# A block kernel's first section: both column halves per k tile, high weight parts leading

### What does this kernel compute?

```python
def rmsnorm(x, g):
    x32 = x.astype(jnp.float32)
    y = x32 * lax.rsqrt(jnp.mean(x32 * x32, axis=-1, keepdims=True) + EPS)
    return y.astype(x.dtype) * g
...
    xn = rmsnorm(x, norm_mix)
    z = xn @ w_in                       # (256 x 1024) @ (1024 x 8192): conv B, C, X; Q, K, V; gates A, B
    branch_a = (bg * causal_dwconv(cg * xa, conv_a_w)) @ w_out_a
    qh = rmsnorm(heads(q), q_norm)
    kh = rmsnorm(heads(k), k_norm)
    o = moba_attention(qh, kh, heads(v))          # causal softmax attention at this length
    branch_b = o.transpose(0, 2, 1, 3).reshape(b, s, D_ATTN) @ w_out_b
    merged = jax.nn.sigmoid(ga) * branch_a + jax.nn.sigmoid(gb) * branch_b
    x = x + merged @ w_o
    hn = rmsnorm(x, norm_ffn)
    u = causal_dwconv(hn @ w_up, ffn_conv_w) + ffn_conv_b
    x = x + (jax.nn.silu(gate) * val) @ w_down
```

### Which lines change?

The first section goes through a list `FIRST` of 16 pairs (k tile, half): both halves for k 0, 1 and 2, then half 0 for k 3 to 7, then half 1 for k 3 to 7. All four units are loaded in quarters in that order, with pieces of x between, and the first piece of x is issued by ScalarE's queue. For each pair the products of the high weight part come first, by the high and the low part of x, and that of the low weight part last; each waits for what it needs alone. The squares of x are folded in place by three additions in place of one reduction, and at other places of the ScalarE and VectorE programs. ScalarE waits for `rx` only before it takes the first banks, after the high part of the next unit. There are 11 warm-up matmuls in place of 9.

```diff
@@ -41,9 +41,10 @@
 MASKED = -3.0e38
 UNIT = 2048
 SLOTS = 4
-WARM_UPS = 9
+WARM_UPS = 11
 XT_PARTS = [(0, KT + SEQ), (KT + SEQ, KT + 2 * SEQ)] + [(KT + 2 * i * SEQ, KT + 2 * (i + 1) * SEQ) for i in range(1, 4)]
-QUARTERS = 12
+FIRST = [(k, c) for k in range(3) for c in range(2)] + [(k, c) for c in range(2) for k in range(3, 8)]
+CLOSES = {(3, 0): (1, 1), (7, 0): (2, 1), (3, 1): (3, 1), (7, 1): (4, 1)}
 
 
 SEC_V = 2
@@ -112,7 +113,7 @@
         nm_first = xT_cols[:, 0:KT]
         xT_feat = xT_cols[:, KT:KT + 2048].rearrange("p (k t) -> p k t", k=KT)
         xT_sq = gflat[:, 2048:4096].rearrange("p (k t) -> p k t", k=KT)
-        x_sums = gflat[:, 1024:1024 + SEQ]
+        x_sums = xT_sq[:, 0, :]
         xn_feat = qflat[:, 4096:6144].rearrange("p (k t) -> p k t", k=KT)
         u_feat = qflat[:, 0:2048].rearrange("p (k t) -> p k t", k=KT)
         conv_feat = qflat[:, 2048:4096].rearrange("p (k t) -> p k t", k=KT)
@@ -154,7 +155,7 @@
         gffn_landed, prm_landed = sem("gffn_landed"), sem("prm_landed")
         raw_landed = [sem(f"raw_landed{s}") for s in range(SLOTS)]
 
-        quarter_landed = [raw_landed[q // 4] if q % 4 == 3 else sem(f"quarter_landed{q}") for q in range(QUARTERS)]
+        quarter_landed = {(k, c): raw_landed[2 * c + k // 4] if k % 4 == 3 else sem(f"quarter_landed{k}_{c}") for k, c in FIRST}
         quarter_hi, quarter_lo = sem("quarter_hi"), sem("quarter_lo")
         ffn_landed = [sem(f"ffn_landed{s}") for s in range(SLOTS)]
         out_stored = sem("out_stored")
@@ -166,6 +167,7 @@
         xT_landed = [sem(f"xT_landed{i}") for i in range(len(XT_PARTS))]
         xT_hi, xT_ready = sem("xT_hi"), sem("xT_ready")
         x_squared, x_summed, x_totalled = sem("x_squared"), sem("x_summed"), sem("x_totalled")
+        x_folded = sem("x_folded")
         x_rms_step, x_rms = sem("x_rms_step"), sem("x_rms")
         xn_ready, xn_hi, xn_split = sem("xn_ready"), sem("xn_hi"), sem("xn_split")
         diag_ready, r_broadcast, r_row_ready = sem("diag_ready"), sem("r_broadcast"), sem("r_row_ready")
@@ -191,13 +193,21 @@
         silu_ready, s_product, s_hi, s_ready = sem("silu_ready"), sem("s_product"), sem("s_hi"), sem("s_ready")
         down_ready, out_ready = sem("down_ready"), sem("out_ready")
 
-        def quarter(q):
-
-            return slice(q % 4 * UNIT // 4, (q % 4 + 1) * UNIT // 4)
-
-        def quarter_count(q):
-
-            return q - q // 4 + 1
+        def quarter(part, k, c):
+
+            return part[:, 2 * c + k // 4, k % 4 * (UNIT // 4):(k % 4 + 1) * (UNIT // 4)]
+
+        def quarter_count(k, c):
+
+            at = FIRST.index((k, c))
+            return at + 1 - sum(FIRST.index(q) < at for q in CLOSES)
+
+        def wait_quarter(engine, closed, counted, k, c):
+
+            if (k, c) in CLOSES:
+                engine.wait_ge(closed, CLOSES[k, c][0])
+            else:
+                engine.wait_ge(counted, quarter_count(k, c))
 
         block = ctx.enter_context(nc.Block())
 
@@ -213,25 +223,21 @@
                 for t in range(TT):
                     sp.dma_start(x_tok[:, t, cols], x[t * P:(t + 1) * P, cols]).then_inc(x_landed[t][c], 16)
 
-            def load_quarter(q):
-                sp.dma_start(raw[:, q // 4, quarter(q)], stream[q // 4, :, quarter(q)]).then_inc(quarter_landed[q], 16)
+            def load_quarter(k, c):
+                cols = slice(k % 4 * (UNIT // 4), (k % 4 + 1) * (UNIT // 4))
+                sp.dma_start(quarter(raw, k, c), stream[2 * c + k // 4, :, cols]).then_inc(quarter_landed[k, c], 16)
 
             def load_xT(i):
                 a, b = XT_PARTS[i]
                 sp.dma_start(xT_cols[:, a:b], xT[:, a:b]).then_inc(xT_landed[i], 16)
 
-            load_xT(0)
-            load_quarter(0)
-            load_xT(1)
-            load_quarter(1)
-            for i in range(2, len(XT_PARTS)):
-                load_xT(i)
-                load_quarter(2 * i - 2)
-                load_quarter(2 * i - 1)
-            for q in range(KT, QUARTERS):
-                load_quarter(q)
+            for k, c in FIRST:
+                load_quarter(k, c)
+                if k < 3 and c == 1:
+                    load_xT(k + 1)
+                if (k, c) == (3, 0):
+                    load_xT(4)
             sp.dma_start(prm[:], params).then_inc(prm_landed, 16)
-            sp.dma_start(raw[:, 3, :], stream[3, :, :]).then_inc(raw_landed[3], 16)
 
             with sp.Fori(1, U_FFN // SLOTS) as i:
                 for s in range(SLOTS):
@@ -312,29 +318,31 @@
                 split_ahead(n % SLOTS, n // SLOTS + 1)
 
 
-            def quarter_hi_part(q):
-                act.wait_ge(quarter_landed[q], 16)
-                act.activation(w_hi[:, q // 4, quarter(q)], raw[:, q // 4, quarter(q)],
-                               ACT.Copy).then_inc(hi_ready if q % 4 == 3 else quarter_hi, 1)
+            def quarter_hi_part(k, c):
+                act.wait_ge(quarter_landed[k, c], 16)
+                ins = act.activation(quarter(w_hi, k, c), quarter(raw, k, c), ACT.Copy)
+                if (k, c) in CLOSES:
+                    ins.then_inc(hi_ready, CLOSES[k, c][1])
+                else:
+                    ins.then_inc(quarter_hi, 1)
+
+            act.dma_start(xT_cols[:, 0:XT_PARTS[0][1]], xT[:, 0:XT_PARTS[0][1]]).then_inc(xT_landed[0], 16)
 
             act.wait_ge(half_ready, 1)
             act.activation(mx[:, 0, :], half[:, 0:2], ACT.Copy)
 
-            def xT_hi_part(i):
-                act.wait_ge(xT_landed[i], 16)
-                for k in (i,) if i < 2 else (2 * i - 2, 2 * i - 1):
-                    act.activation(acts[:, 1, k, 0, :], xT_feat[:, k, :], ACT.Copy,
-                                   scale=nm_first[:, k:k + 1]).then_inc(xT_hi, 1)
-
-            for i in range(len(XT_PARTS)):
-                xT_hi_part(i)
-                for q in (i,) if i < 2 else (2 * i - 2, 2 * i - 1):
-                    quarter_hi_part(q)
-            quarter_hi_part(KT)
-            act.activation(xT_sq, xT_feat, ACT.Square).then_inc(x_squared, 1)
-            for q in range(KT + 1, QUARTERS):
-                quarter_hi_part(q)
-            split_hi(3, raw_landed, 16)
+            def xT_hi_part(k):
+                act.wait_ge(xT_landed[k if k < 2 else k // 2 + 1], 16)
+                act.activation(acts[:, 1, k, 0, :], xT_feat[:, k, :], ACT.Copy, scale=nm_first[:, k:k + 1]).then_inc(xT_hi, 1)
+
+            for k, c in FIRST[0:12]:
+                if c == 0:
+                    xT_hi_part(k)
+                if (k, c) == (7, 0):
+                    act.activation(xT_sq, xT_feat, ACT.Square).then_inc(x_squared, 1)
+                quarter_hi_part(k, c)
+            for k, c in FIRST[12:]:
+                quarter_hi_part(k, c)
 
 
             def qkv_section(i, squares):
@@ -347,6 +355,8 @@
                     if s % 2:
                         c = s // 2
                         act.wait_ge(weights_used, i * SLOTS + (s + 1))
+                        if squares and i == 0:
+                            act.wait_ge(x_rms, 1)
                         if not squares and c == 0:
                             act.wait_ge(xn_split, 1)
                         for t in range(TT):
@@ -371,7 +381,6 @@
                 act.activation(qkT[:, u % 2, 1, :], qkT_ps[:, SEQ:2 * SEQ], ACT.Copy,
                                scale=prm[:, PC_KN:PC_KN + 1]).then_inc(qkT_ready, 1)
 
-            act.wait_ge(x_rms, 1)
             qkv_section(0, True)
             act.wait_ge(xn_ready, 1)
             qkv_section(1, True)
@@ -536,14 +545,13 @@
                 dve.tensor_tensor(w_lo[:, slot, :], raw[:, slot, :], w_hi[:, slot, :].bitcast(F32),
                                   ALU.subtract).then_inc(lo_ready, 1)
 
-            def quarter_lo_part(q):
-                if q % 4 == 3:
-                    dve.wait_ge(hi_ready, q // 4 + 1)
+            def quarter_lo_part(k, c):
+                wait_quarter(dve, hi_ready, quarter_hi, k, c)
+                ins = dve.tensor_tensor(quarter(w_lo, k, c), quarter(raw, k, c), quarter(w_hi, k, c).bitcast(F32), ALU.subtract)
+                if (k, c) in CLOSES:
+                    ins.then_inc(lo_ready, CLOSES[k, c][1])
                 else:
-                    dve.wait_ge(quarter_hi, quarter_count(q))
-                dve.tensor_tensor(w_lo[:, q // 4, quarter(q)], raw[:, q // 4, quarter(q)],
-                                  w_hi[:, q // 4, quarter(q)].bitcast(F32), ALU.subtract).then_inc(
-                                      lo_ready if q % 4 == 3 else quarter_lo, 1)
+                    ins.then_inc(quarter_lo, 1)
 
             def broadcast_rms(r, rms, count):
 
@@ -557,23 +565,24 @@
                 dve.tensor_copy(r_row[:], r_ps[which][:, 0:SEQ]).then_inc(r_row_ready, 1)
                 dve.wait_ge(r_row_ready, count)
 
-            def xT_lo_part(i):
-                for k in (i,) if i < 2 else (2 * i - 2, 2 * i - 1):
-                    dve.wait_ge(xT_hi, k + 1)
```

(83 more changed lines are left out.)

### What does the profiler show before the change?

One profiled execution on the slowest core, in us unless ns is written; L12 is line 12 of the kernel. 1 busy time (PEld: TensorE's weight loads), 2 busy tenths in 40 slices (PEclk: granted clock), 3 DMA queues, 4 the chain that ended last, 5 costly groups with the idle time before them and its releaser, 6 DMA issues.

```text
span 464.9 us, 6685 instructions
## 1 busy us (share of the span) xinstructions
PE 458.3 (99%) x2430; PEld 390.6 (84%) x2430; DVE 357.9 (77%) x465; ACT 258.2 (56%) x318; POOL 11.9 (3%) x21
## 2 busy tenths in 40 slices
PE   8899999999999999999999999999999999999997
PEld 7788888888888888888888788888888888888885
DVE  4869674877775579868778578989988888987874
ACT  6767654554553745356455337667655655655631
POOL 1000040000000000000000020000000000000000
PEclk9999999999999999999999999999999999999999
DMA  8966954343435445544776255246655555555002
GB/s 246 394 239 221 354 185 180 104 168 114 158 103 194 168 170 182 181 180 171 275 281 221 92 180 187 85 159 223 250 183 180 180 180 186 180 186 219 41 0 90
DMA packets 14561, 84.76 MB, mean 182 GB/s; under 512 B 1616, under 2 KB 2000, under 8 KB 5072
## 3 DMA queue, kind: packets, MB, share of 16 engines
q1 hardware_dynamic: 14544, 84.53, 51.0%
HBM read 83.47 MB, written 1.05 MB: 182 GB/s over the span
## 4 chain that ended last, share of the span: by engine, by line
PE 93%; DVE 3%; DMA 2%; SPq 1%; ACT 1%; issue 0%
PE bank L869 40%; PE bank L871 20%; PE bank L852 9%; PE bank L854 9%; PE bank L853 9%; DMA raw<-stream 2%; DVE gates L575 1%; SPq L217 1%; PE bank L941 1%; PE bank L950 1%; PE bank L968 1%; DVE qkv L845 1%; PE bank L960 1%; SPq L221 1%; PE bank L952 0%; PE bank L1013 0%
## 5 line engine op out<-in xcount | busy, mean ns | idle before, releaser
L869 PE MATMUL bank<-acts,w_hi 128*128 128x512 f32 (+1 forms) x800 | 285.5, 400 | 0.0
L871 PE MATMUL bank<-acts,w_lo 128*128 128x256 f32 (+1 forms) x800 | 224.6, 281 | 0.0
L536 DVE TENSOR_TENSOR w_lo<-raw,w_hi 128x2048 fp32r<-128x2048 f32 x74 | 169.1, 2289 | 36.2 <-ACT w_hi L304 35.8
L869 PEld LDWEIGHTS bank<-acts,w_hi 128*128 128x128 f32 x800 | 150.4, 188 | 36.6 <-DVE acts L754 0.3
L304 ACT ACTIVATE w_hi<-raw 128x2048 fp32r<-128x2048 f32 x74 | 141.2, 1914 | 25.1 <-PE bank L854 15.0
L871 PEld LDWEIGHTS bank<-acts,w_lo 128*128 128x128 f32 x800 | 151.1, 189 | 0.4
L852 PE MATMUL bank<-w_hi,acts 128*128 128x512 f32 x216 | 86.0, 398 | 2.2 <-DVE w_lo L544 2.1
L853 PE MATMUL bank<-w_lo,acts 128*128 128x512 f32 x216 | 84.8, 393 | 0.0
L854 PE MATMUL bank<-w_hi,acts 128*128 128x512 f32 x216 | 84.8, 393 | 0.0
L852 PEld LDWEIGHTS bank<-w_hi,acts 128*128 128x128 f32 x216 | 40.9, 189 | 12.2 <-DVE w_lo L544 3.2
L854 PEld LDWEIGHTS bank<-w_hi,acts 128*128 128x128 f32 x216 | 41.0, 190 | 9.0
(11 more groups left out here) (102 smaller groups left out, 260.7 us busy)
## 6 DMA issues: line engine op xcount, KB each, us to landing
raw<-stream SPq DMA_DIRECT2D x74, 1024.0 KB, 4.8
raw<-stream SPq DMA_DIRECT2D x12, 256.0 KB, 6.5
x_tok<-x SPq DMA_DIRECT2D x4, 256.0 KB, 5.9
out<-qkv SPq DMA_DIRECT2D x4, 256.0 KB, 2.1
qkv<-xT SPq DMA_DIRECT2D x3, 256.0 KB, 6.0
qkv<-norm_ffn SPq DMA_DIRECT2D x1, 512.0 KB, 6.8
qkv<-xT SPq DMA_DIRECT2D x1, 132.0 KB, 2.3
qkv<-xT SPq DMA_DIRECT2D x1, 128.0 KB, 3.2
```

Of the source, the lines that this page charges most:

```text
L536: dve.tensor_tensor(w_lo[:, slot, :], raw[:, slot, :], w_hi[:, slot, :].bitcast(F32), ALU.subtract).then_inc(lo_ready, 1)
L869: pe.matmul(pair[:, a, :], w_hi[:, slot, tile_cols], both, start=k == 0, stop=False)
L871: last = pe.matmul(cross, w_lo[:, slot, tile_cols], hi, start=False, stop=k == KT - 1)
```

### How long did it take before?

| what | value |
| --- | --- |
| median of 3 runs | 466.48 us (466.41 to 467.63) |
| profiled execution, its own time | 467.0 us |
| its span | 464.9 us |
| PE busy | 458.3 us (99%) |
| DVE busy | 357.9 us (77%) |
| ACT busy | 258.2 us (56%) |
| DMA | mean 182 GB/s |

### What did the forecast say?

TensorE, busy 99% of the span, was taken as the bound. Best case 6.15 + 21.9 + 0.34 = 28.4 us saves 3.4 us, slow stretch unchanged 1.6, likeliest 2.8: 463.7 us, range 462.7 to 465.2.

### Faster or slower?

The edit saved 0.68% of the run time.

The kernel after takes 463.52 us, the median of 6 runs (463.34 to 465.12), against 466.76 us (466.40 to 467.63) of 6 runs before: ratio 0.9932, 95% interval 0.9916 to 0.9948. It is faster by 3.2 us.

What follows compares the result with a forecast made beforehand.

Steps and rivals of the forecast that it cites:

- TensorE's losses in the first section: First section, 5.93 to 31.79 us: slow products 1.75 us, a stand 1.47 us, row totals 0.34 us; savings reach the end almost in full.
- the slow products left as they were: First section, case in which the slow stretch of early products stays unchanged: 1.6 us saved, against 3.4 us at best.
- 1.75 us of slow products: Products from 5.93 to 9.51 us start about 0.43 us apart, eight steps, 1.75 us too long; an unbroken stretch should shorten this.
- 1.47 us of stand: TensorE stands from about 21.35 to 22.82 us, as VectorE's 3.82 us row-sum reduction delays a low part; this should go.
- Eleven warm-ups: Before the first product: 22 instructions at 0.234 us end at 6.15 instead of 5.19 us; the 0.74 us pause vanishes, fast pace sooner.
- The first product: Start of the first section: a leading product needing only high parts is ready when warm-ups end at 6.15 us, 0.2 us later.
- The folds: Row sums on VectorE: three folding additions over 1,792 elements cost about 2.1 us, and the 1.47 us stand should go.
- The next unit: Behind the first section: low part ready at 28.2 us, just before the broadcast ends at 28.8; tight but holds.
- The other side: First section: square ahead of a high part and interleaved loads starve TensorE for over 4 us, 467.5 us; chance of slower 0.02.

### Why was the prediction right, and where its steps were not?

**The time.** Forecast were 463.7 us, 462.7 to 465.2, and faster with 0.87; measured were 463.52 us, 3.2 us less than before. The claim that TensorE's losses in the first section would reach the end in full held: the broadcast that closes the section starts 3.18 us earlier (28.61 against 31.79 us) and the span is 3.2 us shorter.

**The main cause.** The section ends when the later of two paths is through, and the change shortened both. The path that ended last leads through VectorE's row sums and the first low weight part that it makes after them. TensorE can't go on to the later products before that part is ready. Before, it let TensorE go on at 22.82 us with 36 of the 96 products still to do, 8.97 us; after, at 23.32 us with 20 still to do, 5.29 us. That is -3.68 + 0.50 = -3.18 us, the whole gain. Four profiles with the old order show how stiff the stretch is: with and without slow products, with the reduction or the folds, the broadcast came 8.96 to 8.97 us behind that product.

The other path is TensorE's own. In the kernel before, its products would have reached the broadcast at 30.32 us (31.79 - 1.47) without the stand, the 1.47 us in which it waited for that low part. So with the slow products left as they were, a shorter path through VectorE could have given 1.5 us and no more; the prediction had put 1.6 us on that case. In the kernel after, TensorE's own path is 0.3 us shorter than the other: the slow products are gone (1.75 us) and the first product starts 0.31 us earlier.

**What moved the two.** The three folding additions in place of the reduction shorten VectorE's path: alone on the kernel before they gave 465.31 us, ratio 0.9968, 1.5 us. The new place of the sums, behind twelve quarters instead of ten, with a last unit split in quarters too, puts 12 more products ahead of that low part, and the leading high-weight products 4 more. That place alone wasn't tried, so its share is argued from the count of products and not shown. A profile of the kernel before with the folds and 11 warm-ups limits it: TensorE stood only 0.43 us there for the low part behind the sums, so a later place of the sums alone could hardly have given more, although the broadcast started 1.58 us later than in the kernel after (30.19 against 28.61 us). The rest is TensorE's own path, with a first product at 6.30 us in place of 5.62 and short stands behind it. Neither of the two changes that feed TensorE carries that rest by itself. With half 0 wholly ahead of half 1 as before, but the sums in the new place, the kernel took 463.71 us; with the old order of products within a pair, 463.84 us. Both undone together, the last unit whole again, and the first piece of x back on the other queue were not tried.

**The step that failed: slow pace as a term of the sum.** The prediction added 1.75 us of slow products and 1.47 us of stand, as if each were lost by itself and each could be had alone. Counted along TensorE in the kernel after, the sum does close: 1.75 + 1.18 (the stand went from 1.47 to 0.29) + 0.31 for the earlier start are 3.24 us. But the slow products were worth nothing by themselves. With 11 warm-ups alone on the kernel before they were gone (0.34 us or less from start to start where TensorE didn't wait) and the kernel took 466.17 us, ratio 0.9996 (0.9978 to 1.0015), which leaves room for a gain of 1.0 us at most. TensorE came to the same low part earlier and waited for it. Nor was folding enough to turn the fast pace into time: with the folds and 11 warm-ups on the kernel before it took 465.24 us, where the sum of the two terms asked for 463.3. What was missing there is what the prediction had no term for: the sums two quarters later, and products that wait for high parts alone. That these came with the same change, and that the total of 3.2 us then fitted, was in part luck. A pace pays only up to the next wait that something else ends.

The chain before had said so: it went from a load through ScalarE's high part and square, VectorE's low part and the 3.74 us reduction to the product at 22.82 us, and not through TensorE's first products. The prediction read the list of TensorE's losses and not this chain.

**Eleven warm-ups.** The prediction held that an unbroken stretch of 22 warm-up instructions would bring the fast pace sooner. The kernel after did run fast from its first product, but with 9 warm-ups it had only four slow products and took 463.26 us. Nor do 11 assure the fast pace: with half 0 wholly ahead of half 1 the 22 instructions took 5.06 us, and the first four products 1.68 us against 1.05. So the fast first products of the kernel after may be a chance of its one profiled execution. The pause doesn't decide the pace either: on the kernel before with folds and 9 warm-ups, TensorE stood 1.53 us ahead of its first product and the products were fast at once. What differed was the warm-ups themselves: 18 instructions took 3.65 us there and 4.21 us before, so in that execution the fast pace had come in the midst of them.

The Trainium skill, "TensorE: Matmul & The Clock Gate", section "What's actually happening", says that the warm-up is a matter of time and not of a number of matmuls. The traces agree that the number doesn't decide: behind 18 warm-up instructions the first products were 0.43 us apart in one kernel and 0.23 us in another. But the time since the first of them didn't decide it either, as both began at 0.98 us and the pace rose before 4.7 us in one and near 9.3 us in the other. In no pair of kernels here did two more warm-ups move the time.

**The first product.** Said was a start 0.2 us later, at 6.15 us, as the warm-ups would end there. It came 0.3 us earlier, at 5.62 us. The last warm-ups ran fast (22 took 4.80 us, not 5.15), but that is the smaller part: with the reduction put back the 22 took 5.06 us and the first product still started at 5.70. A start is worth something only when TensorE itself is last. With the old order of products it began at 6.59 us and the closing broadcast 0.75 us later than in the kernel after; the two profiled executions were 0.70 us apart (464.23 and 463.53 us), the medians 0.3.

**The folds.** Estimated at 2.1 us, they took 2.40, and one reduction in their place cost 1.3 us (464.80 us), with TensorE standing 1.27 us. That the stand would vanish was nearly right: 0.3 us is left. But the folds alone didn't do it: on the kernel before, TensorE still stood about 1.0 us for that low part with 9 warm-ups, 0.43 us with 11.

**The next unit.** The prediction called it tight: low part ready at 28.2 us, TensorE there at 28.8. It was 28.82 against 29.05. The move of ScalarE's wait is what makes it hold. With the wait put back ahead of the unit's high part the first product of the next section stood 0.99 us and the kernel took 464.68 us, 1.2 us more. So two parts of the change are shown to be needed, the folds and the unit split ahead of the row scale: undoing one alone gave back 1.3 and 1.2 us. These don't add up with the other shares, since they follow each other on one chain.

**The other side.** Starvation by the square ahead of a high part didn't come: the square ran from 16.60 to 18.50 us, and TensorE had products throughout.

### What carries over to other kernels?

When a busy engine has a slow stretch and, later, a wait that another engine ends, the two losses don't add up: follow the chain that ended last back from the wait, and if it leaves the engine there, nothing saved ahead of it counts as long as that wait stays. For such a wait count the work that still lies behind it: moving independent work ahead of it is worth as much as making its chain shorter, up to the point where the engine has no time left before the wait. Beyond that point the two losses must go together, and the slow stretch counts again. And behind each such wait that is moved, look for the next: here 1.2 us would have been lost at the following unit without a third edit.

### What did the runs show of the hardware?

- The reduction of the squares over the k tiles (256 sums of 8 elements, 256 elements apart) took VectorE 3.82 us for 2,048 elements, a subtraction of two tensors of 2,048 elements 2.29 us, and a reduction of 1,024 elements that lie next to each other, in 8 sums of 128 elements (L608), 1.21 us. Per element that is 1.87, 1.12 and 1.18 ns. So it is not reducing as such that is slow here; whether it is the distance of the elements or the short sums isn't shown, as the two reductions differ in both. The Trainium skill, "VectorE: DVE Perf Modes", section "Rules for kernel authors", expects 1x of a reduction, the basic rate of one result per cycle, and advises to consider restructuring it. The reduction of 1.21 us runs at nearly the rate of the subtraction, the one of 3.82 us is well slower, and the advice paid: three folds over 1,792 elements in all took 2.40 us.
- The moment at which TensorE's pace doubled differed between runs with the same warm-ups: 18 of them took 4.21 us in one kernel and 3.65 us in another, and the first products were slow in one (until 9.5 us) and fast in the other. The 22 warm-ups of seven kernels took 4.45 to 5.06 us. The granted clock read 1.00 in these stretches in both, so only the durations showed which of the two levels, 1.2 or 2.4 GHz, TensorE was at: 0.43 us and 0.23 us from one product of 512 columns to the next.
- The square of x began at 14.53, 15.20, 15.38 and 16.36 us in the four profiles with the old order, as the loads ahead of it landed. In a kernel whose chain hangs on these loads that scatter should go into the time. The runs fit this but don't show it: ten took 464.80 to 466.47 us with the folds on the kernel before, against 463.69 to 463.84 us in four of the kernel after with the halves in turn, where TensorE alone is the chain.
